# The 16 meta keys of two attention heads worked on as one item of 64 rows

**Trace summary.** The page is one execution under the profiler, slowest core; times in us unless marked ns, Lnnn a source line. Parts: engine busy times, 40 slices in busy tenths (PEclk is TensorE's granted clock), DMA queues, the critical chain, the costliest instruction groups (busy, mean ns, idle before and its releaser), DMA issues.

```text
span 1550.3 us, 21091 instructions
## 1 busy us (share of the span) xinstructions
PE 1480.0 (95%) x6895; PEld 1014.1 (65%) x6895; DVE 1233.9 (80%) x1144; ACT 1003.3 (65%) x808; POOL 377.8 (24%) x306
## 2 busy tenths in 40 slices
PE   5989999995999999999999999999999999999995
PEld 5866654354666666666676676666666676676662
DVE  4233554235999999999999999999999999999995
ACT  4233444232677777777777777777777777777773
POOL 3002222001222222223333222222223333222221
PEclk8999999996999999999999999999999999999997
DMA  8200102417899999999999999999999999999954
GB/s 297 79 31 5 51 0 109 179 46 263 323 367 369 380 364 378 369 373 371 366 371 364 372 370 369 379 364 384 362 373 363 371 360 377 363 367 391 374 195 143
DMA packets 92842, 454.70 MB, mean 293 GB/s; under 512 B 11343, under 2 KB 11713, under 8 KB 60049
## 3 DMA queue, kind: packets, MB, share of 16 engines
q1 hardware_dynamic: 84288, 432.34, 72.8%
q0 software_dynamic: 8528, 22.04, 6.5%
HBM read 438.93 MB, written 20.12 MB: 296 GB/s over the span
## 4 chain that ended last, share of the span: by engine, by line
PE 79%; DVE 2%; ACT 1%; DMA 1%; issue 0%; POOL 0%; POOLq 0%; ACTq 0%; DVEq 0%
PE bank L672 70%; PE bank L635 4%; PE bank L666 3%; PE bank L687 1%; PE bank L624 0%; PE bank L539 0%; DMA sum_rows<-misc,row_idx 0%; PE bank L660 0%; PE bank L565 0%; DVE ring L1393 0%; PE bank L614 0%; PE bank L584 0%; DVE res L1387 0%; DMA ring<-sum_rows 0%; PE bank L570 0%
## 5 line engine op out<-in xcount | busy, mean ns | idle before, releaser
L672 PE MATMUL bank<-parts 128*96 128x512 f32 x3072 | 991.1, 397 | 2.2 <-ACT misc L917 2.2
L1162 DVE TENSOR_TENSOR low<-ring,parts 128x2048 fp32r<-128x2048 f32 x384 | 870.2, 2287 | 72.7 <-ACT parts L871 72.5
L871 ACT ACTIVATE parts<-ring 128x2048 fp32r<-128x2048 f32 x384 | 738.5, 1924 | 273.3 <-PE bank L672 273.2
L672 PEld LDWEIGHTS bank<-parts 128*96 128x96 f32 x3072 | 496.9, 162 | 223.1 <-issue 15.2
L672 PE MATMUL bank<-low,parts 128*96 128x512 f32 x1536 | 607.1, 395 | 0.0
L672 PEld LDWEIGHTS bank<-low,parts 128*96 128x96 f32 x1536 | 248.3, 162 | 99.2
L1491 POOL DMA_INDIRECT misc<-ffn_rows,tok_idx x32 | 79.7, 2492 | 641.6 <-DVE tok_idx L1252 641.6
L528 PE MATMUL bank<-parts 128*128 128x512 f32 (+4 forms) x888 | 153.5, 333 | 5.5 <-DVE parts L1009 2.8
L528 PEld LDWEIGHTS bank<-parts 128*128 128x128 f32 (+1 forms) x888 | 131.0, 194 | 30.9 <-DVE parts L1009 7.2
L1514 POOL DMA_INDIRECT gate_rows_sb<-gate_rows,gate_idx x32 | 87.7, 2741 | 25.0 <-POOL gate_idx L1511 25.0
L1009 DVE TENSOR_TENSOR parts<-ring,parts 128x512 fp32r<-128x512 f32 x40 | 29.5, 737 | 71.7 <-ACT parts L775 71.7
(11 more groups left out here) (202 smaller groups left out, 886.6 us busy)
## 6 DMA issues: line engine op xcount, KB each, us to landing
ring<-in_w_gu_dram SPq DMA_DIRECT2D x256, 1024.0 KB, 7.6
ring<-in_w_down_dram SPq DMA_DIRECT2D x128, 1024.0 KB, 7.1
ring<-in_w_in_dram SPq DMA_DIRECT2D x6, 2048.0 KB, 9.2
ring<-in_w_out_dram SPq DMA_DIRECT2D x1, 4096.0 KB, 12.9
res<-in_x_dram SPq DMA_DIRECT2D x4, 512.0 KB, 5.6
sum_rows<-misc SPq DMA_DIRECT2D x4, 512.0 KB, 12.6
ffn_rows<-ring SPq DMA_DIRECT2D x4, 512.0 KB, 2.8
ring<-sum_rows SPq DMA_DIRECT2D x4, 512.0 KB, 5.1
```

Source lines behind the costliest of these rows:

```text
L672: mm = pe.matmul(out_bank[0:SLOTS, :], lhs[:, x_half, k, :], w[:, q * 512:(q + 1) * 512], start=(start and n == 0), stop=(stop and n == 2))
L871: act.activation(stage[:, g % STAGES, :, :], src, ACT.Copy).then_inc(hi_done, step_of(it, g))
L1162: v.tensor_tensor(dst, src, stage[:, g % STAGES, :, :].bitcast(F32), ALU.subtract).then_inc(lo_done, step_of(it, g))
```

**Timings so far.**

| | before |
|---|---|
| time, median of 3 | 1555.05 us |
| profiled execution | 1552.14 us, its span 1550.3 us, mean granted clock 0.98 |
| TensorE busy | 1480.0 us (95%) |
| VectorE busy | 1233.9 us (80%) |
| ScalarE busy | 1003.3 us (65%) |
| GpSimd busy | 377.8 us (24%) |
| share of TensorE in the chain that ended last | 79% |

**Reference program.**

```python
q, k, v, cb, cc, cx = jnp.split(n @ w_in[l], cuts, axis=-1)
...
# stick_breaking_attention, for a block of queries i
z = jnp.einsum('bhqd,bhkd->bhqk', qb, kb).astype(jnp.float32) * scale
valid = (kpos < qpos) & (kpos >= pad)
log_keep = jnp.where(valid, -jax.nn.softplus(z), 0.0)
later = lax.cumsum(log_keep, axis=3, reverse=True) - log_keep
log_w = jax.nn.log_sigmoid(z) + later
w = jnp.where(valid, jnp.exp(log_w), 0.0)
outs.append(jnp.einsum('bhqk,bhkd->bhqd', w.astype(vb.dtype), vb))
...
h = h + mixed @ w_out[l]
h = h + moe(rms_norm(h, g_ffn[l]), ...)
```

**Modification.** The meta items of the two heads of a pair become one item of 64 rows: head 0 in rows 0 to 31, head 1 in rows 32 to 63, of each 16 meta keys and 16 others whose rows drop out. Scores of both heads go to one bank, VectorE and ScalarE work on 64 rows once, one triangle product with a mask of two blocks serves both heads, the later sums are two products on column tiles 0 and 32, and the attended values are taken from rows 0 and 32. A mask (`pair_tri`) is built by GpSimd, and the meta values are copied by DMA to partitions 32 to 47.

```diff
+        PAIRED = 32
+
+        def meta(s):
+            return att_items[s][1] < 0
+
+        def merged(s):
+            return meta(s) and s % 2 == 1
+
+        def home(s):
+            return s - 1 if merged(s) else s
+
+        def rows_of(s):
+            return 2 * PAIRED if meta(s) else P
+
+        def items_at(s):
+            return 2 if meta(s) else 1
...
+                if n == 4:
+                    evac_wait(sp_, jobs.index(("v", 0, 0)))
+                    sp_.dma_start(vN[PAIRED:PAIRED + META, 0, :], vN[0:META, 0, :]).then_inc(v_meta_in, 16)
...
+            pe.wait_ge(pair_mask, 3)
             def scores(s):
                 h, b = att_items[s]
                 t0, keys = span(b)
...
                 r = HD * (h % 2)
                 if s >= LB:
                     pe.wait_ge(w_done, s - LB + 1)
-                pe.matmul(banks[s % LB][0:keys, 0:T - t0], kT[r:r + HD, h // 2, k0:k0 + keys],
+                r0, rows = (PAIRED * (h % 2), PAIRED) if meta(s) else (0, P)
+                pe.matmul(banks[home(s) % LB][r0:r0 + rows, 0:T - t0], kT[r:r + HD, h // 2, k0:k0 + rows],
                           qT[r:r + HD, h // 2, t0:T], start=True, stop=True).then_inc(z_done, 1)
 
             def log_weights(i):
                 h, b = att_items[i]
                 t0, keys = span(b)
-                L = banks[i % LB]
-                if b >= 0:
-                    pe.wait_ge(masked, masks_before[i + 1])
-                else:
-                    pe.wait_ge(sp_done, i + 1)
+                L = banks[home(i) % LB]
+                if b < 0:
+                    if h % 2 == 0:
+                        pe.wait_ge(sp_done, i + 2)
+                        pe.matmul(L[0:2 * PAIRED, 0:T], pair_tri, sp[i % NSP][0:2 * PAIRED, 0:T], start=False, stop=True, skip_group_check=True)
+                    pe.wait_ge(later_done, masks_before[i - 1])
+                    r0 = PAIRED * (h % 2)
+                    pe.matmul(L[r0:r0 + PAIRED, 0:T], neg_one[:, 0:PAIRED], later[h % 2][:, 0:T],
+                              start=False, stop=True, skip_group_check=True).then_inc(logw_done, 1)
+                    return
+                pe.wait_ge(masked, masks_before[i + 1])
                 mm = pe.matmul(L[0:keys, 0:T - t0], neg_tri[0:keys, 0:keys], sp[i % NSP][0:keys, 0:T - t0],
                                start=False, stop=True, skip_group_check=True)
                 if b != 3:
...
                     pe.wait_ge(w_masked, masks_before[i + 1])
                 else:
                     pe.wait_ge(w_done, i + 1)
+                    pe.wait_ge(v_meta_in, 16)
+                    r0 = PAIRED * (h % 2)
                 if b == 3 and h % 2 == 0 and h >= 4:
                     pe.wait_ge(att_copied, h // 2 - 1)
-                pe.matmul(banks[OB + (h // 2) % 2][r:r + HD, t0:T], vN[0:keys, b + 1, HD * h:HD * (h + 1)],
-                          wT[i % NW][0:keys, 0:T - t0], start=(b == 3), stop=True,
+                if b >= 0:
+                    r0 = 0
+                pe.matmul(banks[OB + (h // 2) % 2][r:r + HD, t0:T], vN[r0:r0 + keys, b + 1, HD * h:HD * (h + 1)],
+                          wT[home(i) % NW][r0:r0 + keys, 0:T - t0], start=(b == 3), stop=True,
                           skip_group_check=True).then_inc(av_done, 1)
...
+                if s >= 3 and not merged(s - 3):
                     i = s - 3
-                    h, b = att_items[i]
-                    t0, keys = span(b)
-                    act.wait_ge(logw_done, i + 1)
+                    t0, _ = span(att_items[i][1])
+                    rows, count = rows_of(i), items_at(i)
+                    act.wait_ge(logw_done, i + count)
                     if i >= NW:
-                        act.wait_ge(av_done, i - NW + 1)
-                    act.activation(wT[i % NW][0:keys, 0:T - t0], banks[i % LB][0:keys, 0:T - t0], ACT.Exp).then_inc(w_done, 1)
-                if s < NI:
-                    h, b = att_items[s]
-                    t0, keys = span(b)
-                    a = za[s % NA][0:keys, 0:T - t0]
-                    act.wait_ge(abs_done, s + 1)
-                    act.activation(a, a, ACT.Exp, scale=-1.0).then_inc(exp_done, 1)
-                    act.wait_ge(exp_done, s + 1)
-                    act.activation(a, a, ACT.Ln, bias=1.0).then_inc(ln_done, 1)
+                        act.wait_ge(av_done, i - NW + (2 if meta(i - NW) and not merged(i - NW) else 1))
+                    act.activation(wT[i % NW][0:rows, 0:T - t0], banks[i % LB][0:rows, 0:T - t0], ACT.Exp).then_inc(w_done, count)
+                if s < NI and not merged(s):
+                    t0, _ = span(att_items[s][1])
+                    count = items_at(s)
+                    a = za[s % NA][0:rows_of(s), 0:T - t0]
+                    act.wait_ge(abs_done, s + count)
+                    act.activation(a, a, ACT.Exp, scale=-1.0).then_inc(exp_done, count)
+                    act.wait_ge(exp_done, s + count)
+                    act.activation(a, a, ACT.Ln, bias=1.0).then_inc(ln_done, count)
                 if s in split_at:
                     w_upper(split_at[s])
                 for n in range(HEAD_JOBS, len(jobs)):
...
             v.wait_ge(zeros_out, 16 * (NT + 1))
             v.wait_ge(masks_ready, 3)
             for s in range(NI + 1):
-                if s < NI:
-                    h, b = att_items[s]
-                    t0, keys = span(b)
-                    v.wait_ge(z_done, s + 1)
+                if s < NI and not merged(s):
+                    t0, _ = span(att_items[s][1])
+                    rows, count = rows_of(s), items_at(s)
+                    v.wait_ge(z_done, s + count)
                     if s >= NA:
                         v.wait_ge(sp_done, s - NA + 1)
-                    v.tensor_scalar(za[s % NA][0:keys, 0:T - t0].bitcast(I32), banks[s % LB][0:keys, 0:T - t0].bitcast(I32),
-                                    0x7FFFFFFF, None, ALU.bitwise_and).then_inc(abs_done, 1)
-                if s >= 1:
+                    v.tensor_scalar(za[s % NA][0:rows, 0:T - t0].bitcast(I32), banks[s % LB][0:rows, 0:T - t0].bitcast(I32),
+                                    0x7FFFFFFF, None, ALU.bitwise_and).then_inc(abs_done, count)
+                if s >= 1 and not merged(s - 1):
                     i = s - 1
                     h, b = att_items[i]
-                    t0, keys = span(b)
-                    v.wait_ge(ln_done, i + 1)
+                    t0, _ = span(b)
+                    rows, count = rows_of(i), items_at(i)
+                    v.wait_ge(ln_done, i + count)
                     if i >= NSP:
                         v.wait_ge(logw_done, i - NSP + 1)
                         v.wait_ge(later_done, masks_before[i - NSP + 1])
-                    v.scalar_tensor_tensor(out=sp[i % NSP][0:keys, 0:T - t0], in0=banks[i % LB][0:keys, 0:T - t0], scalar=0.0,
-                                           in1=za[i % NA][0:keys, 0:T - t0], op0=ALU.max, op1=ALU.add).then_inc(sp_done, 1)
+                    v.scalar_tensor_tensor(out=sp[i % NSP][0:rows, 0:T - t0], in0=banks[i % LB][0:rows, 0:T - t0], scalar=0.0,
+                                           in1=za[i % NA][0:rows, 0:T - t0], op0=ALU.max, op1=ALU.add).then_inc(sp_done, count)
                     if b >= 0:
                         v.wait_ge(sp_done, i + 1)
                         v.tensor_tensor(sp[i % NSP][:, 0:P], sp[i % NSP][:, 0:P], causal, ALU.mult).then_inc(masked, 1)
...
+            g.memset(pair_tri, 0.0).then_inc(pair_mask, 1)
+            g.wait_ge(pair_mask, 1)
+            for n, r0 in enumerate((0, PAIRED)):
+                g.tensor_copy(pair_tri[r0:r0 + META, r0:r0 + META], neg_tri[r0:r0 + META, r0:r0 + META]).then_inc(pair_mask, 1)
+                g.wait_ge(pair_mask, n + 2)
```

**Outcome.** The kernel needs nearly the same time, 0.31% less.

The changed kernel takes 1551.72 us, the median of 20 runs (1542.59 to 1554.53), against 1555.62 us before, also of 20 (1552.16 to 1559.15). The medians are 3.90 us apart. The ratio over all runs (not that of the two medians, which is 0.9975) is 0.9969, 95% interval 0.9960 to 0.9979: 3.3 to 6.2 us faster. The time lies in the predicted range, 4.7 us above the predicted 1547.

The account below looks back on a forecast made before the run. TensorE was taken to pace attention (busy 18.63 of 20 us at full clock). Removing 1.80 to 1.87 us per pair, 7.2 to 7.5 us for four, plus a few tenths, was to give 1547 us, range 1543.5 to 1554.

Parts of the forecast that it names:

- The size of what is removed: Meta steps of attention: TensorE's log-weight products shrink by 1.80 to 1.87 us a pair, 7.2 to 7.5 us for four.
- one triangle of 0.96 us: Each pair's meta step: one triangle product serves both heads instead of two, removing 0.96 us.
- 0.84 to 0.91 us of the later sums: Each pair's meta step: the two later sums share the array on two column tiles, removing 0.84 to 0.91 us.
- The rival of serial row tiles: Meta scores and attended values run serially: 0.96 and about 1.0 us back per pair, nearly 8; 1555 us; no separate chance.
- the gain should reach the end in full: After attention: experts start only when it is finished, so the whole saving, 7.2 to 7.5 us, should come off the time.
- what VectorE and ScalarE lose is slack: Attention: TensorE sets the pace, so dropping one of two passes each on VectorE and ScalarE is slack; no size given.
- a few tenths: Next item after a meta step: second head's scores no longer wait for a second exponential, gaining a few tenths.

**Why the prediction was right in its direction and too large in its size.**

The kernel became faster because four meta steps of attention hold less work for TensorE. It gained 3.3 to 6.2 us instead of the forecast 8; in the profiled attention stretch 4.03 us instead of about 7, because TensorE then ran two short stretches at half clock. The main cause of the gain is shown by putting work back: with two idle products of 512 columns behind each pair's later sums, and all else of the change kept, the ratio to the kernel before was 0.9998 (0.9984 to 1.0013), against 0.9969 (0.9960 to 0.9979) and 0.9957 (0.9944 to 0.9971) in two sets of runs of the change. That the time still lies in the range of 1543.5 to 1554 us is owed to the width of the range: no term of the forecast stood for a fall of the clock.

- **The size of what is removed was right.** The forecast took one triangle of 0.96 us and 0.84 to 0.91 us of the later sums out of each pair, 7.2 to 7.5 us in all. A meta step's log weights fell from 3.84 to 1.98 us in each of four pairs, 7.4 us. With idle products put into waits, so that the clock stayed at full, the stretch from the first pair's meta scores to the output projection became 7.1 to 7.2 us shorter than before. The two later sums took 1.05 us on column tiles 0 and 32, where they had taken 1.92. The Trainium skill, page "TensorE: Matmul & The Clock Gate", section "Why this matters for your kernels", says that products with few output rows run together when their outputs lie in different column groups; the 1.05 us agree.
- **The rival of serial row tiles did not happen.** The prediction's strongest way to no gain was that products from two row tiles into one bank run one after the other. The two heads' meta scores into one bank took 1.05 us where the two banks of before took 1.03 (last two pairs), and the attended values from rows 0 and 32 took 1.07 in both. The Trainium skill, page "TensorEngine Tiling (Array Packing)", section "Gotcha 1: PSUM Pressure", says that different row tiles cannot use the same bank at the same time; with different column tiles the measurement says that they can, and it decides.
- **The step that failed: "the gain should reach the end in full".** I read the full clock of the stretch before as given. The forecast took the whole saving for a gain in time. In both profiles of the changed kernel the granted clock falls to 0.50, the lower of its levels (1.2 instead of 2.4 GHz), behind the first meta step and in the second width norm. There 24 instructions of a projection took 4.51 us instead of 3.12, and three products of the width norm 4.42 instead of 2.84: 1.39 + 1.58 = 2.97 us. From the first meta scores to the output projection the kernel saved 4.03 us; with idle products put into the waits ahead of the falls it stayed at full clock and saved 7.21. Its time then was 1545.51 us, ratio 0.9937 (0.9924 to 0.9949).
- **The step behind it: "what VectorE and ScalarE lose is slack".** On average it is. The second head's next scores no longer wait for a second exponential and end 0.8 us earlier (0.70 us for both heads instead of 1.50). The forecast counted a few tenths for this; it came out as a gain and a loss. In the first pair TensorE then waits 0.62 us for VectorE's mask and 1.13 us for its weight parts, where before only the 1.13 stood, and the 0.8 us were turned into a wait. In the second pair a wait of 1.34 us for VectorE took them back and 0.6 us more: from the attended values to the next projection it is 3.05 us instead of 2.43. Only in the third pair, where no wait follows, did they come off: 237.90 - 236.26 = 1.64 us instead of 244.41 - 241.97 = 2.44. The first fall of the clock stands right behind the two waits, and it hangs on them: with 256 and 384 idle columns in these two alone, the projection took 3.13 us at full clock and the kernel 1546.53 us, ratio 0.9942 (0.9926 to 0.9958). This rests on three profiles with the waits unfilled and two with them filled.
- **What stays open.** The second fall, in the second width norm, was there in all three profiles that had the first (two of the change, one with idle products behind its later sums). Its own waits of 1.54 and 0.63 us stood unfilled in three profiles without the first fall (two of the kernel before, one with the first waits alone filled), and there it was in none. Filling the first waits alone removed it too. Why it goes with the first is not shown. The Trainium skill, page "TensorE: Matmul & The Clock Gate", section "What's actually happening", says that the gate sets the rate by how busy the array has been of late, and that its watching isn't aligned with the start of the kernel. That would let a shift of the work by some us decide whether a wait is answered by a fall; no run here shows the alignment. Nor is it shown in how many of the change's 32 runs the falls stand, as two were profiled, with a mean granted clock of 0.977 and 0.975: the 9 runs at 0.98 or more took 1542.59 to 1550.38 us, the other 23 took 1547.09 to 1554.71. Nor is it shown why the filled kernel's time fell by more (7.9 to 11.8 us) than its stretch (7.2 us), and why two sets of runs of the same change gave 3.3 to 6.2 and 4.5 to 8.7 us (4 of 20 and 5 of 12 of their runs were at 0.98 or more); the parts ahead of the meta steps and behind the output projection differ from one profile to the next by several us with either kernel.

**What to carry to other kernels.**

A product taken out of a full TensorE queue was worth about its own time here (7.1 to 7.2 of 7.4 us) as long as the clock stayed at full, and what is removed can be read to a few hundredths of a us from starts in the timeline. What it opens behind it has to be read too: look which wait grows when the queue gets shorter, and read the granted clock of that window: two waits of 1.75 us together, in a nearly full queue, cost 1.4 us more in slow products. A wait is not always answered so: the pair of 1.54 and 0.63 us in the second width norm was followed by half clock in three profiles and by full clock in three others. Where a wait can't be closed, an idle product in it may be worth trying, but only where there is a wait: the one that met none, in the kernel before, cost 0.86 us.

**What the runs showed of the hardware that was not expected.**

- The clock fell behind two waits of 0.62 and 1.13 us that stood 0.5 us apart, where TensorE had been busy for 11.09 of the 12 us from 140 to 152 us; behind the 1.13 us wait alone, in both profiles of the kernel before, it did not.
- In the window of 152 to 158 us of the changed kernel it then averaged 0.72, and a projection of 24 instructions took 4.51 us instead of 3.12.
- More work made the kernel faster: idle products of 256 and 384 columns, which compute nothing that is used, shortened the stretch from the first pair's meta scores to the output projection from 150.69 to 147.64 us.
- This stretch at the same clock repeats to 0.01 us from one profile to another (154.71 and 154.71 us; 150.68 and 150.69), while the whole time spreads over 7 to 12 us.
